# Both heads' attention scores from one full-row matmul on a zero-padded q

## The diff under test

q is kept as `qz`, 128 rows by two heads by 2048 columns. In column set 0 the rows of head 1 are zero, in set 1 the rows of head 0. One matmul with k's full 128 rows as weights and 256 moving columns (128 of each set) gives the scores of both heads. VectorE still writes normalised q in one instruction, into set 0; SyncE then moves rows 64 to 127 from set 0 to set 1 by DMA and, when that has landed, overwrites them in set 0 with zeros. GpSimd zeroes the first 64 rows of set 1 once at the start, and one more DMA copies those zeros to the second buffer. A score bank now holds one query block of both heads, so the exponentials wait for their own bank, and both masks of a unit are one VectorE instruction whose mask is read with a stride. To make room, the ring of squares goes from 4 to 3 tiles, two rings of the gate share their memory, and the stored masks shrink.

```diff
-    qT = [sb("qT_a", [128, T], BF16)]
+
+    qz = [sb("qz_a", [128, 2, T], BF16)]
     kT = [sb("kT_a", [128, 2 * T], BF16)]
-    sq = ring("sq", 4, [128, 512], BF16)
+    sq = ring("sq", 3, [128, 512], BF16)
...
-    tg = ring("tg", 2, [128, 512], F32)
     SG_BASE = end[0]
     sg = ring("sg", 4, [128, 512], F32)
-    ty = ring("ty", 2, [128, 512], F32)
+    tg = ty = ring("ty", 2, [128, 512], F32)
...
+    def q_moved(st):
+
+        return 32 * sum(qk_buf(x) == qk_buf(st) for x in range(st + 1)) + 16 * qk_buf(st)
...
-                qv = qT[qk_buf(st)][:].rearrange("p (r j) -> p r j", r=d)
+                qv = qz[qk_buf(st)][:].rearrange("p h (r j) -> p h r j", r=d)
                 kv = kT[qk_buf(st)][:, 0:d * lk].rearrange("p (r j) -> p r j", r=d)
                 pe.wait_ge(ve_qk, QK_END[st])
-                pe.wait_ge(*left(prior["s0", ns]))
-                pe.wait_ge(*left(prior["s1", ns]))
+                pe.wait_ge(d_q[qk_buf(st)], q_moved(st))
                 for bi, (r, cc) in enumerate(pair_of(p, u)):
+                    bk = ("s0", "s1")[bi], ns
+                    pe.wait_ge(*left(prior[bk]))
                     for pc in range(2):
-                        for h in range(2):
-                            rows = slice(64 * h, 64 * h + 64)
-                            o_ = (bi * 2 + pc) * 128
-                            k0 = 128 * (cc + pc)
-                            mm = tn.matmul(bank[("s0", "s1")[h], ns][:, o_:o_ + 128], kv[rows, r, k0:k0 + 128],
-                                           qv[rows, r, 128 * cc:128 * cc + 128], start=True, stop=True)
-                            if bi == 1 and pc == 1:
-                                mm.then_inc(pe_s, 1)
+                        k0 = 128 * (cc + pc)
+                        mm = tn.matmul(bank[bk][:].rearrange("p (h c q) -> p h c q", h=2, c=2)[:, :, pc, :], kv[:, r, k0:k0 + 128],
+                                       qv[:, :, r, 128 * cc:128 * cc + 128], start=True, stop=True)
+                    mm.then_inc(pe_s, 1)
                 ns += 1
...
-                pe.wait_ge(ve_m, 2 * npv + 2)
+                pe.wait_ge(ve_m, npv + 1)
                 pe.wait_ge(*left(prior["pv", npv]))
                 for bi, (r, cc) in enumerate(pair_of(p, u)):
                     for h in range(2):
                         for pc in range(2):
                             o_ = (bi * 2 + h) * 128
                             mm = tn.matmul(bank["pv", npv][:, o_:o_ + 128], Vaug[:, r * (nbo_of(p) + 1) + cc + pc, h, :],
-                                           E[npv % 4][:, h, bi, pc, :], start=(pc == 0), stop=(pc == 1))
+                                           E[npv % 4][:, bi, h, pc, :], start=(pc == 0), stop=(pc == 1))
...
-                if nq >= 4:
-                    ac.wait_ge(pe_n, nq - 3)
-                sc.activation(sq[nq % 4][:, 0:n], bank["q", nq][:, 0:n], AF.Square).then_inc(ac_sq, 1)
+                if nq >= 3:
+                    ac.wait_ge(pe_n, nq - 2)
+                sc.activation(sq[nq % 3][:, 0:n], bank["q", nq][:, 0:n], AF.Square).then_inc(ac_sq, 1)
...
-                ac.wait_ge(pe_s, 2 * ne + 2)
                 if ne >= 4:
                     ac.wait_ge(pe_pv, ne - 3)
-                for h in range(2):
-                    sc.activation(E[ne % 4][:, h].rearrange("p b c q -> p (b c q)"), bank[("s0", "s1")[h], ne][:], AF.Exp, scale=8.0).then_inc(ac_e, 1)
+                for bi in range(2):
+                    ac.wait_ge(pe_s, 2 * ne + bi + 1)
+                    sc.activation(E[ne % 4][:, bi].rearrange("p h c q -> p (h c q)"), bank[("s0", "s1")[bi], ne][:], AF.Exp, scale=8.0).then_inc(ac_e, 1)
...
-                if n >= 2:
-                    ac.wait_ge(ve_x, x_no["g1", (n - 2) // 4, (n - 2) % 4] + 1)
+                if g >= 2:
+                    ac.wait_ge(ve_x, x_no["g1", hp, g - 2] + 1)
+                elif hp:
+                    ac.wait_ge(ve_yb, 4 * hp)
...
-                for bi, (r, cc) in enumerate(pair_of(st % 3, u)):
-                    ev = E[nm % 4][:, :, bi].rearrange("p h c q -> p h (c q)")
-                    mk = maskH if cc == 0 else maskN
-                    ve_.tensor_tensor(ev, ev, mk.rearrange("p (h x) -> p h x", h=2), ALU.mult).then_inc(ve_m, 1)
+
+                c0, c1 = (cc for r, cc in pair_of(st % 3, u))
+                mk = bass.AP(cb_t, C_MN if c0 else C_MH, [pcb, [(C_MN if c1 else C_MH) - (C_MN if c0 else C_MH), 2], [0, 2], [1, 256]])
+                ev = E[nm % 4][:].rearrange("p b h c q -> p b h (c q)")
+                ve_.tensor_tensor(ev, ev, mk, ALU.mult).then_inc(ve_m, 1)
...
+        gp.memset(qz[0][0:64, 1, :], 0.0).then_inc(po_z, 1)
...
+            elif k == "qk2" and t[2] == 3:
+
+                st = t[1]
+                b = qk_buf(st)
+                sp.wait_ge(po_z, 1)
+                sp.wait_ge(ve_qk, QK_END[st] - len(qk_list(st % 3)) + 4)
+                if st == 3:
+                    sy.dma_start(out=qz[1][0:64, 1, :], in_=qz[0][0:64, 1, :]).then_inc(d_q[1], 16)
+                sy.dma_start(out=qz[b][64:128, 1, :], in_=qz[b][64:128, 0, :]).then_inc(d_q[b], 16)
+                sp.wait_ge(d_q[b], q_moved(st) - 16)
+                sy.dma_start(out=qz[b][64:128, 0, :], in_=qz[0][0:64, 1, :]).then_inc(d_q[b], 16)
...
-    cb[:, C_MN:C_MN + 512] = np.concatenate([P, Cm, P, Cm], 1)
+    cb[:, C_MN:C_MN + 256] = np.concatenate([P, Cm], 1)
     flag = 1.0 if half == 1 else 0.0
-    cb[:, C_MH:C_MH + 512] = np.concatenate([flag * P, Cm, flag * P, Cm], 1)
-    cb[:, C_TRIL:C_TRIL + 128] = P
+    cb[:, C_MH:C_MH + 256] = np.concatenate([flag * P, Cm], 1)
...
```

More of the change, by code:

```diff
@@ L24 @@
 COL_GB = COL_GA + 1024
-C_MN, C_MH, C_TRIL, C_ID, C_BD, C_ONE = 0, 512, 1024, 1152, 1280, 1408
-C_W = 1536
+C_MH, C_MN, C_ID, C_BD, C_ONE = 0, 256, 512, 640, 768
+C_W = 896
 F_LNG, F_LNB, F_GQ, F_GK, F_EPS, F_EPS64, F_W = 0, 8, 16, 19, 22, 23, 24
@@ L354, in build_program @@
     rst = ring("rst", 3, [128, 4], F32)
-    ACC0_BASE = end[0]
+    ACC0_BASE = P0S_BASE + 32768
+    assert end[0] <= ACC0_BASE
+    end[0] = ACC0_BASE
     acc = [sb("acc_a", [128, 2, T], F32)]
-    tg = ring("tg", 2, [128, 512], F32)
     SG_BASE = end[0]
     sg = ring("sg", 4, [128, 512], F32)
-    ty = ring("ty", 2, [128, 512], F32)
+    tg = ty = ring("ty", 2, [128, 512], F32)
     E_BASE = end[0]
@@ L363, in build_program @@
     xt += [sb(f"xtx{i}", [128, D], F32, at=SG_BASE + 4096 * i) for i in range(2)]
-    qT.append(sb("qT_b", [128, T], BF16, at=P0S_BASE))
+    qz.append(sb("qz_b", [128, 2, T], BF16, at=P0S_BASE))
     kT.append(sb("kT_b", [128, 2 * T], BF16))
@@ L370, in build_program @@
     vn = ring("vn", 6, [128, 1024], BF16)
-    sta = ring("sta", 3, [128, 64], F32)
     assert end[0] <= E_BASE
@@ L374, in build_program @@
     cst = sb("cst", [128, 8, 128], F32)
+    sta = ring("sta", 3, [128, 64], F32)
     aws_t = sb("awst", [128, 4, 128], F32, at=PB_BASE)
@@ L396, in build_program @@
     ps = [nc.alloc_psum_tensor(f"ps{i}", [128, 512], F32) for i in range(8)]
-    maskN = cb_t[:, C_MN:C_MN + 512]
-    maskH = cb_t[:, C_MH:C_MH + 512]
-    trilW = cb_t[:, C_TRIL:C_TRIL + 128]
+    trilW = cb_t[:, C_MN:C_MN + 128]
     ident = cb_t[:, C_ID:C_ID + 128]
@@ L405, in build_program @@
     eps64_c = cf_t[:, F_EPS64:F_EPS64 + 1]
+    pcb = list(cb_t[:].ap[0])
     pa = list(Vaug[:].ap[0])
@@ L491, in build_program @@
     d_w = [S(f"d_w{i}") for i in range(NW)]
+    d_q = [S(f"d_q{i}") for i in range(2)]
     d_wv = [S(f"d_wv{i}") for i in range(2)]
@@ L505, in build_program @@
         S("ve_" + n) for n in ("bs", "ag", "vn", "se", "wm", "wt", "cst", "sa", "m2", "ya", "m1", "mc", "f"))
-    po_gu, po_mT = S("po_gu"), S("po_mT")
+    po_z, po_gu, po_mT = S("po_z"), S("po_gu"), S("po_mT")
     def w_freed(key):
@@ L593, in tensor_program @@
                 pe.wait_ge(*left(prior["n", nn]))
-                tn.matmul(bank["n", nn][:, 0:n], bdones, sq[nn % 4][:, 0:n], start=True, stop=True).then_inc(pe_n, 1)
+                tn.matmul(bank["n", nn][:, 0:n], bdones, sq[nn % 3][:, 0:n], start=True, stop=True).then_inc(pe_n, 1)
                 nn += 1
@@ L786, in scalar_program @@
                 ac.wait_ge(ve_acc, 24 * (hp + 1))
-                if n >= 2:
+                if g >= 2:
                     ac.wait_ge(ve_yb, n - 1)
+                else:
+                    ac.wait_ge(ve_x, x_no["g1", hp, g + 2] + 1)
                 sc.activation(y[0:64, :], a[64:128, 0, tsl], AF.Ln).then_inc(ac_dl, 1)
@@ L872, in vector_program @@
                 if what == "q":
-                    dst, j0, gc = qT[qk_buf(st)][:].rearrange("p (r j) -> p r j", r=d), t0 // d, F_GQ + p
+                    dst, j0, gc = qz[qk_buf(st)][:, 0, :].rearrange("p (r j) -> p r j", r=d), t0 // d, F_GQ + p
                 else:
```

## What the kernel has to compute

```python
q = _rmsnorm(qkv[:, :, p, 0], qn_g[p])
k = _rmsnorm(qkv[:, :, p, 1], kn_g[p])
...
s = jnp.einsum('bdcqhe,bdckhe->bdchqk', qb, kk).astype(jnp.float32) * (hd ** -0.5)
...
band = (dist >= 0) & (dist <= n)
...
s = jnp.where(mask[:, None], s, NEG)
m = jnp.max(s, axis=-1, keepdims=True)
e = jnp.exp(s - m)
den = jnp.sum(e, axis=-1, keepdims=True)
p = (e / den).astype(v.dtype)
o = jnp.einsum('bdchqk,bdckhe->bdcqhe', p, vv)
```

## The kernel as it stood

| | before |
|---|---|
| median of 3 runs | 1066.59 us (1064.22 to 1089.28) |
| profiled execution | 1063.73 us; span of the page 1061.4 us |
| mean granted TensorE clock of the cores | 0.961 to 0.965 |
| TensorE busy | 940.7 us, 89% |
| VectorE busy | 602.3 us, 57% |
| ScalarE busy | 526.5 us, 50% |
| chain that ended last | TensorE 68%, ScalarE 11%, VectorE 7%, issue 7%, DMA 5% |
| score matmuls (L629), slowest core | first at 83.6 us, last at 607.7 us; 768 of them recorded |
| idle of TensorE from 60 to 620 us, by what ended it | L629 waits for VectorE's k (L882): 17.0 us in 15 waits; transposes (L577) for a normalised tile (L861): 10.6 us in 11; L611 for the accumulators (L923): 8.9 us in 9; any of its work for the exponential (L772): 8.1 us in 12 |

### Its profile

One profiled execution on the slowest core, in us unless ns is written; L12 is line 12 of the kernel. 1 busy time (PEld: TensorE's weight loads), 2 busy tenths in 40 slices (PEclk: granted clock), 3 DMA queues, 4 the chain that ended last, 5 costly groups with the idle time before them and its releaser, 6 DMA issues.

```text
span 1061.4 us, 20199 instructions; the slowest of 8 cores (1055.4 to 1062.4 us)
## 1 busy us (share of the span) xinstructions
PE 940.7 (89%) x7154; PEld 538.5 (51%) x7264; DVE 602.3 (57%) x894; ACT 526.5 (50%) x946; POOL 162.0 (15%) x161
## 2 busy tenths in 40 slices
PE   2658769998799988999888979899999999999898
PEld 1336454664566645666455834444444444444343
DVE  7736795557676576765777776856553222222233
ACT  5655867657676576765777365643332121221100
POOL 2000000010000100000010000025454333332100
PEclk9789889999899998999989989999999999999999
DMA  9942521140330403303058000004455734550187
GB/s 244 215 105 58 119 72 11 11 38 5 31 31 1 40 2 31 31 3 31 2 68 83 22 1 1 1 1 40 41 55 73 77 36 41 49 51 1 65 300 269
DMA packets 101617, 62.53 MB, mean 59 GB/s; under 512 B 88720, under 2 KB 92816, under 8 KB 101520
## 3 DMA queue, kind: packets, MB, share of 16 engines
q0 software_dynamic: 91728, 26.61, 25.4%
q1 hardware_dynamic: 7344, 25.71, 7.0%
q10 hardware_dynamic: 2448, 8.91, 2.6%
HBM read 79.44 MB, written 8.39 MB: 83 GB/s over the span
## 4 chain that ended last, share of the span: by engine, by line
PE 68%; ACT 11%; DVE 7%; issue 7%; DMA 5%; ACTq 0%; POOL 0%; DVEq 0%; another core or an unknown queue 0%; POOLq 0%; SPq 0%
PE ps L559 50%; PE ps L611 12%; DMA wr<-w_in 4%; ACT lr L763 3%; PE ps L645 2%; PE ps L629 2%; ACT E L772 2%; ACT lr L765 2%; ACT sq L754 1%; DMA xt<-xh 1%; DVE hb L861 1%; ACT junk L743 1%; PE ps L594 1%; PE ps L577 1%; ACT ty L790 1%
## 5 line engine op out<-in xcount | busy, mean ns | idle before, releaser
L559 PE MATMUL ps<-hTo,wr 128*128 128x512 bf16 x1860 | 437.1, 385 | 17.7 <-DVE hTo L866 8.4
L559 PEld LDWEIGHTS ps<-hTo,wr 128*128 128x128 bf16 x1920 | 185.0, 99 | 227.8 <-issue 26.0
L1049 POOL DMA_DIRECT2D wr<-w_in x72 | 63.7, 894 | 497.5 <-PE ps L611 335.6
L754 ACT ACTIVATE sq<-ps 128x512 bf16<-128x512 f32 (+1 forms) x120 | 69.9, 585 | 119.2 <-PE ps L559 118.5
L772 ACT ACTIVATE E<-ps 128x512 bf16<-128x512 f32 x192 | 102.5, 589 | 38.7 <-PE ps L629 38.5
L611 PE MATMUL ps<-wr,hTo 128*128 128x128 bf16 x1536 | 114.9, 230 | 5.4 <-ACT E L772 3.8
L611 PEld LDWEIGHTS ps<-wr,hTo 128*128 128x128 bf16 x1536 | 104.3, 123 | 8.9 <-issue 5.9
L1011 DVE SCALAR_TENSOR_TENSOR m<-ta,ps 128x512 f32<-128x512 f32 x32 | 22.0, 688 | 145.7 <-PE ps L559 145.7
L907 DVE TENSOR_TENSOR E<-E,cbt 128x512 bf16<-128x512 bf16 x192 | 72.9, 422 | 26.5 <-ACT E L772 26.3
L763 ACT ACTIVATE lr<-ps,cft 128x512 f32<-128x512 f32 (+1 forms) x120 | 81.4, 678 | 6.0 <-remote 3.1
L765 ACT ACTIVATE lr<-lr 128x512 f32<-128x512 f32 (+1 forms) x120 | 74.5, 621 | 11.0
(11 more groups left out here) (87 smaller groups left out, 1094.7 us busy)
## 6 DMA issues: line engine op xcount, KB each, us to landing
wr<-w_in POOLq DMA_DIRECT2D x72, 256.0 KB, 6.1
xt<-xh SPq DMA_DIRECT2D x16, 512.0 KB, 3.7
xf<-xo ACTq DMA_DIRECT2D x16, 512.0 KB, 5.6
out<-ot SPq DMA_DIRECT2D x16, 512.0 KB, 5.5
xt<-xo SPq DMA_DIRECT2D x12, 512.0 KB, 9.6
xtx<-xo SPq DMA_DIRECT2D x4, 512.0 KB, 11.9
Wv<-w_in POOLq DMA_DIRECT2D x2, 1024.0 KB, 14.8
wr<-w_oa POOLq DMA_DIRECT2D x8, 256.0 KB, 6.7
```

The costliest lines, as they stand in the source:

```text
L559: mm = tn.matmul(bank[:, 0:n], lhs(kc), rhs(kc), start=(kc == 0), stop=(kc == nk - 1))
L754: sc.activation(sq[nq % 4][:, 0:n], bank["q", nq][:, 0:n], AF.Square).then_inc(ac_sq, 1)
L1049: gp.dma_start(out=wr[n % NW][:, 0:4 if what == "ob" else 8, :], in_=src).then_inc(d_w[n % NW], 16)
```

## A guess before measuring

The prediction took TensorE as mostly setting the pace where the change acts, earlier sharing the bound with ScalarE and VectorE. Its sum was 1066.6 + 7 - 2 + 5 = 1076.6, so 1076 us, range 1060 to 1090.

## Timing with the edit

New time over old: 1.0067, so slower.

The changed kernel takes 1072.58 us (median of 5 runs, 1072.38 to 1095.53), the kernel before 1066.59 us in the same comparison: a ratio of 1.0067, 95% interval 1.0045 to 1.0088, so slower by about 7 us. The profiled execution has core spans from 1062.2 to 1070.6 us.

A forecast was written before the change was run, and what follows sets the result against it.

The forecast's parts named there:

- The halo loads wait behind the copies: SyncE's queue, steps 0 and 1: halo loads wait there for the fourth q and a transfer; 5 us for both stalls.
- two to four projections: Steps 0 and 1: the slack set against about 9 us for copy and load together.
- the copies of q themselves are hidden behind the k projections: Moves of q between column sets: hidden behind five or more k projections.
- Four matmuls of 256 columns cost 0.10 us more than the eight of 64 rows, and some 7 us of it reach the end: TensorE's scores: 0.43 us against 0.33 us on each of 96 units, 9.6 us in all, some 7 us reaching the end.
- With TensorE the limit for about three quarters of the units: Score units: TensorE limits about three quarters, so some 7 of 9.6 us added matmul time reaches the end.
- 2 us back for the earlier exponential and the single mask: First exponential after two matmuls instead of eight, one mask saving at most some 5 us, mostly off path: 2 us back.
- strongest way to the other side: Early steps: earlier exponentials and the single mask shorten waits, fewer gaps lift the clock from 0.92; time about 1058 us.

## Looking back

### Why the direction was right, and why the sum was right for the wrong reasons

**The main cause.** The change makes SyncE's queue, which also loads the halo tiles of x, wait in steps 0 and 1 for the fourth normalised q and for the landing of a move before it may issue the next halo load. The load that step 1 then waits for goes out at 119.13 us, in the kernel before at 79.96 us. TensorE then waits up to 9.7 us for a normalised tile (2.4 us at most before), and when step 1's scores begin the changed kernel is 12.4 us behind, 2.6 us of it because TensorE does the same work at a lower granted clock after the stalls. With the moves issued from ScalarE's queue in these two steps and nothing else altered, the kernel took 0.9972 times the time before (0.9955 to 0.999), where the changed kernel took 1.0067 times (1.0045 to 1.0088). With the moves left where the change put them and the old scores restored, it took 1.0114 times (1.0091 to 1.0136).

**"The halo loads wait behind the copies": right in mechanism, 5 us where it is about 12 us.** The prediction named the right queue and both steps. It took 9 us for move and load together, and from the fourth q at 115.35 us to the tile at 125.38 us it is in fact 10.0 us. What was mis-sized is the slack set against it, "two to four projections". In step 1 a halo tile is taken in after every second task, and ScalarE wanted the next one 1.35 us after the fourth q was written (116.35 us in the kernel before, against 113.88 + 1.12 = 115.00 us). In step 0 four projections do lie between, and still the chip showed waits of 4.23 us on ScalarE and 4.80 us on TensorE. In the kernel before, these loads had gone out long before they were wanted; it is this lead that the queue lost. The first score group came 4.0 us later and the way to step 1's first 8.4 us longer; with the moves in the other queue these were -0.8 and 0.2 us. The forecast that the copies of q themselves are hidden behind the k projections held: from 60 to 160 us the score matmuls waited 5.7 us in both kernels, for VectorE's k and not for a move.

**"Four matmuls of 256 columns cost 0.10 us more than the eight of 64 rows, and some 7 us of it reach the end": wrong; it is nothing.** The rate for 256 columns was right, 0.44 us a group. The comparison failed: it held this 0.44 us against the 0.33 us from the first 64-row matmul to whatever followed, and left out what the switch into 64-row tiles costs the neighbours. The matmul ahead is lengthened by 0.31 - 0.21 = 0.10 us and the v group behind by 0.05 us. 0.10 + 0.33 is 0.43 us, with a v group behind 0.48 us, as much as the new group or more. In step 2, where TensorE hardly idles, the eight units take 46.2 us before and 46.1 us after. The Trainium skill (TensorEngine Tiling (Array Packing), "Key Properties") says that a change of tiling mode drains TensorE; the trace agrees with the direction and puts about 0.1 us on the entry; that these are a drain is not shown.

**"With TensorE the limit for about three quarters of the units": about two thirds at full clock, less in all.** With every old score matmul issued twice, which adds 0.22 us of TensorE's work to each of the 96 units, 21 us in all, the stretch with the scores grew by only 5.7 us. But in the six steps whose granted clock is 1.00 in both kernels 6.9 of 10.7 us came through: 4.2 of 5.3 us in steps 2, 5 and 8, 2.7 of 5.3 us in steps 4, 7 and 10. In steps 3, 6 and 9 the granted clock rose from 0.91 to 0.96 (means over cores and steps) and they became 2.4 us shorter. So the share was little too high, and what it left out is that more work on TensorE came with a higher clock. This rests on one execution of that kernel.

**"2 us back for the earlier exponential and the single mask": about 4 us, and not traced to these two.** With the new scores and no moves at all the kernel takes 0.9963 times the time before (0.9952 to 0.9974). With the moves kept, new scores against old are 1.0067 against 1.0114, about 5 us, so the gain stands in two comparisons. Of the 4 us, 1.5 lie between the first and the last score group; 1.3 lie before the first one, where the cores of one execution differ by up to 6 us, so this part may be chance. The clock moves time between steps: from step 6's first group to step 7's it goes from 44.5 us to about 43 us in most cores, with a granted clock of 0.89 before and 0.96 with the new scores, but step 9 becomes 0.9 us longer at the same 0.92. VectorE's masks save 6.6 us in all (72.9 to 66.3 us, where the forecast had 5), mostly off the path. Which of the banks, masks or matmuls makes the gain was not taken apart. The forecast's strongest way to the other side, shorter waits and a higher clock in the early steps, did not come: with the new scores and no moves steps 0 and 1 took 105.5 us against 105.7 us, at the same granted clocks (0.95 and 0.90).

**The sum.** 7 - 2 + 5 = 10 us forecast; the pieces are about 12 us lost at the start, nothing on TensorE's matmuls and 4 to 5 us gained, which leaves the 7 us measured. Two errors, 7 us too much on the matmuls and 7 us too little on the queue, cancelled; that the total came out near is luck.

### What to carry to other kernels

Before a transfer with a wait goes into a queue, list what stands behind it there: that work gets the wait too, also where it could have gone out long before, and its slack is counted from when its consumer wants it, not from the consumer of the new transfer. Price a group of matmuls from the start of the group ahead to the start of the group behind, since a change of tile shape is paid by the neighbours. When a forecast is a sum of terms, one run that removes a single term tells more than the total, which can agree by chance.

### What the runs showed of the hardware

- Matmuls of two 64-row tiles did run side by side at full rate: eight more of them took 0.22 us, 27 ns each, where a full-row matmul of 128 columns takes 54 ns at the rate of the projections (216 ns for 512 columns). The gain is eaten by fixed costs in a group this short: 0.10 us at the entry, 0.11 us within the first pass, 0.05 us on a following v group.
- One merged mask over 1024 elements per partition takes 691 ns on VectorE, two over 512 took 2 times 419 ns by their durations but 0.76 us of busy time together (72.9 us for 96 pairs): of the 0.15 us that the durations promise, about half had been overlap already.
- Moving 64 rows of 4 KB within SBUF landed 2.9 us after the issue (median), and cost nothing that could be measured where no load stood behind it.
- A stall of 9.69 us cost TensorE more than its length: the granted clock fell from 1.00 to 0.50 during it, and work after it first ran at 0.50. Conversely, with the old scores issued twice the granted clock of steps 3, 6 and 9 was 0.96 instead of 0.91, and these steps took 2.4 us less with more work.
